# Four modulation rows moved from the front to the branches and the output projection

### What is the reference?

```python
def second_block(x, c, w_ada, b_ada, ...):
    mod = jax.nn.silu(c) @ w_ada[l] + b_ada[l]
    shift1, scale1, gate1, shift2, scale2, gate2 = jnp.split(mod[:, None, :], N_MOD, axis=-1)
    h = rms_norm(x, norm1_gain[l]) * (1 + scale1) + shift1
    x = x + gate1 * mixing_sublayer(h, w_in[l], ...)   # ends with y @ w_out
    h = rms_norm(x, norm2_gain[l]) * (1 + scale2) + shift2
    x = x + gate2 * swiglu(h, w_ffn_in[l], w_ffn_out[l])
```

### Which lines change?

The front forms rows 0 to 7 only: the same four on VectorE, and 16 slabs instead of 32 on TensorE. The mixer's projection forms rows 8 to 15. Rows 16 to 19 are summed on VectorE in 32 pieces of 512 KB, which GpSimd's queue loads into three buffers, later two; the pieces stand after the low parts of slabs 39 to 70 counted from the first gate slab (48 is the first branch slab, 64 the first of the output projection): two a slab from 40 to 46, one every second slab in the branches, one a slab in the output projection. TensorE then adds up the partitions in four products, VectorE adds the bias, and GpSimd's queue stores the rows and loads them back on all partitions. The third block of gates is read back into the place of the first, after that has been used.

```diff
-        ROWS_S5 = 12
+        ROWS_S5 = 8
...
-        FOLD_AT = {6: 0, 23: 1}
+        FOLD_AT = {7: 0, 23: 1}
...
+                        if x in FOLD_AT:
+                            fold_pair(FOLD_AT[x])
                         for n in range(ADA_BEFORE[x], ADA_BEFORE[x + 1]):
                             r, j = divmod(n, 4)
-                            if x in FOLD_AT and n == ADA_BEFORE[x + 1] - 1:
-                                fold_pair(FOLD_AT[x])
                             modulate_slab(pe, place_of["ada", ROWS_DVE + r, j], ROWS_DVE + r, j, 5, n == 0,
...
-        sg = [view(pool[:, at_:at_ + 3 * TT * NB], [3, TT, NB]) for at_ in (0, 3 * TT * NB, T2_at)] + [last_gates]
+        sg = [view(pool[:, at_:at_ + 3 * TT * NB], [3, TT, NB]) for at_ in (0, 3 * TT * NB, 0)] + [last_gates]
...
+        scale_homes = [place.take(2 * NB) for _ in range(2)] + [staged]
+        SCALE_PIECES, LAST_STAGED = OB // 2 * KD, 23
+        scale_home = [h % 3 if h <= LAST_STAGED else h % 2 for h in range(SCALE_PIECES)]
...
+        scale_after = [39] + [n for n in range(40, 47) for _ in range(2)] + [47] + list(range(48, 64, 2)) + [63]
+        scale_after += list(range(64, 71))
...
-                gate_loads(sp, 44)
+                gate_loads(sp, B0 + 6)
+                sp.wait_ge(s_free_bank, 3)
                 read_back(2)
                 gate_loads(sp, B0 + 4 * OB)
...
-                sp.wait_ge(s_free_bank, 6)
+                sp.wait_ge(s_free_bank, 9)
                 sp.dma_start(mix_gate, mods[2].partition_broadcast(P)).then_inc(s_mg, 16)
...
+            @block.gpsimd
+            def _(g):
+                for h in range(SCALE_PIECES):
+                    pair, k = divmod(h, KD)
+                    if scale_before[h] >= 0:
+                        g.wait_ge(s_ad, PIECES_FROM + scale_before[h] + 1)
+                    elif scale_home[h] == 2:
+                        g.wait_ge(s_spill, 16 * SPILLED)
+                    c0_ = (FIRST_BRANCH + 2 * pair) * NB
+                    g.dma_start(scale_homes[scale_home[h]], w_ada[k * P:(k + 1) * P, c0_:c0_ + 2 * NB])\
+                     .then_inc(scale_landed(h)[0], 16)
...
+                def scale_rows():
+
+                    pe.wait_ge(s_ad, PIECES_FROM + SCALE_PIECES)
+                    pe.wait_ge(s_free_bank, 3 * OB)
+                    for i in range(4):
+                        last = nc.tensor.matmul(ps[5][32 * i:32 * i + 32, :], ones[:, 0:32],
+                                                scale_sums[i // 2][:, i % 2 * NB:(i % 2 + 1) * NB], start=True, stop=True)
+                    last.then_inc(s_at, 1)
...
+                        if (b, j) == (2, 0):
+                            scale_rows()
...
+                def scale_pieces(n):
+                    for h in range(SCALE_PIECES):
+                        if scale_after[h] == n:
+                            pair, k = divmod(h, KD)
+                            part, c, into = scale_homes[scale_home[h]], condition[:, k:k + 1], scale_sums[pair]
+                            dve.wait_ge(*scale_landed(h))
+                            if k == 0:
+                                ins = v.tensor_scalar(into, part, c, None, ALU.mult)
+                            else:
+                                dve.wait_ge(s_ad, PIECES_FROM + h)
+                                ins = v.scalar_tensor_tensor(into, part, c, into, ALU.mult, ALU.add)
+                            ins.then_inc(s_ad, 1)
+
+                def lows_and_pieces(end):
+                    for n in range(at["DVE"], end):
+                        gate_lows(dve, n + 1)
+                        scale_pieces(n)
...
-                        gate_lows(dve, B0 + 4 * nb + 6)
+                        lows_and_pieces(B0 + 4 * nb + 6)
...
                     else:
                         low_part(dve, gw)
+                        scale_pieces(B0 + 4 * OB)
                     gate(nb, 2)
...
                     low_part(dve, gw + m)
+                    scale_pieces(B0 + 4 * OB + m)
...
+                    if m == 11:
+                        dve.wait_ge(s_moved, moved_from + 16 * OB)
+                        dve.wait_ge(s_at, 3)
+                        v.tensor_tensor(scale_stage, scale_stage, ps[5][:, :], ALU.add).then_inc(s_mba, 1)
+                    if m == 14:
+                        dve.wait_ge(s_rows, 32)
+                        dve.wait_ge(s_moved, moved_from + 16 * (2 * OB + 1))
                         then(v.tensor_scalar(norm_scale, norm_scale, 1.0, None, ALU.add))
-                    if m == 11:
+                    if m == 15:
                         then(v.tensor_tensor(norm_gain, norm_gain, norm_scale, ALU.mult))
```

More of the change, by code:

```diff
@@ L203, in build @@
         FIRST_FFN = ROWS - OB
-        ROWS_MIX = FIRST_FFN - FIRST_LATER
+        ROWS_MIX = 8
+        FIRST_BRANCH = FIRST_LATER + ROWS_MIX
+        assert FIRST_FFN - FIRST_BRANCH == OB == 4
         ADA_BEFORE = [x * 4 * ROWS_PE // (3 * SC) for x in range(3 * SC + 1)]
@@ L1344, in build @@
         s_free = sem("rows_used")
-        s_row = [sem(f"row_gathered{i}") for i in range(GB)]
+        s_row = [sem(f"rows_landed{i}") for i in range(GB)]
         s_gl, s_w = sem("gelu_done"), sem("expert_weights")
@@ L1381, in build, with later_step @@
         assert low_of_step(2 * len(later) - 1) < s5_.n - 3
-        def later_step(dve, n, k0, slabs, into):
+        def later_step(dve, n, k0, slabs, into, between=0):
             h, k = divmod(n, 2)
@@ L1391, in later_step @@
             else:
-                dve.wait_ge(s_ad, n)
+                dve.wait_ge(s_ad, n + between)
                 ins = nc.vector.scalar_tensor_tensor(into, part, c, into, ALU.mult, ALU.add)
@@ L1436, in _ @@
                 bias_rows, mod_rows = [x.rearrange("(r c) -> r c", c=NB) for x in (a["b_ada_2"][0], mod)]
-                sp.dma_start(mod_b[0:ROWS, :], bias_rows).then_inc(s_mb, 16)
+                sp.dma_start(mod_b[0:FIRST_LATER, :], bias_rows[0:FIRST_LATER]).then_inc(s_mb, 16)
                 for i in range(2):
@@ L1460, in _ @@
                     issue(sp, MIX, m, g0 + m)
-                    if m == SLOTS - 1:
-                        sp.dma_start(mod_rows[0:FIRST_LATER], mod_b[0:FIRST_LATER, :]).then_inc(s_mb, 16)
                     if m == SLOTS:
@@ L1842, in mix_rows_ready @@
                     dve.wait_ge(s_msum, 1)
-                    v.tensor_tensor(mod_b[0:ROWS, :], mod_b[0:ROWS, :], ps[6][0:ROWS, :], ALU.add).then_inc(s_mba, 1)
+                    v.tensor_tensor(mod_b[0:FIRST_LATER, :], mod_b[0:FIRST_LATER, :], ps[6][0:FIRST_LATER, :], ALU.add).then_inc(s_mba, 1)
                     dve.wait_ge(s_mba, 1)
@@ L2305, in _ @@
                 act.wait_ge(s_wa, 80)
-                act.wait_ge(s_mb, 32)
                 nc.scalar.copy(wah, wa).then_inc(s_wh, 1)
@@ L3395, in build, with scale_landed @@
         ffn_bias = prod_[:, 1, :]
+        place = Places(pool, T2_at)
+        scale_sums = [place.take(2 * NB) for _ in range(2)]
+        scale_homes = [place.take(2 * NB) for _ in range(2)] + [staged]
+        SCALE_PIECES, LAST_STAGED = OB // 2 * KD, 23
+        scale_home = [h % 3 if h <= LAST_STAGED else h % 2 for h in range(SCALE_PIECES)]
+        scale_before = [max([x for x in range(h) if scale_home[x] == scale_home[h]], default=-1)
+                        for h in range(SCALE_PIECES)]
+        scale_after = [39] + [n for n in range(40, 47) for _ in range(2)] + [47] + list(range(48, 64, 2)) + [63]
+        scale_after += list(range(64, 71))
+        assert len(scale_after) == SCALE_PIECES and scale_after[LAST_STAGED] < 64 == B0 + 4 * OB
+        scale_stage = ytmp[:, 0, :]
+        PIECES_FROM = 2 * len(later)
+        def scale_landed(h):
+            i = scale_home[h]
+            return s_row[i], 16 * (2 * TT * HK // GB + scale_home[:h + 1].count(i))
+        s_moved, moved_from = s_row[3], 16 * (2 * TT * HK // GB)
         def gate_row(b):
@@ L3433, in _ @@
                 sp.wait_ge(slabs_used, gw)
-                sp.dma_start(norm_scale, mods[4].partition_broadcast(P)).then_inc(s_rows, 16)
                 sp.dma_start(norm_shift, mods[3].partition_broadcast(P)).then_inc(s_rows, 16)
@@ L3443, in _ @@
                     for h in later_at.get(m, ()):
-                        sp.wait_ge(s_ad, 2 * (len(later) + h - HALVES + 1))
+                        sp.wait_ge(s_ad, 2 * (len(later) + h - HALVES + 1) + SCALE_PIECES)
                         sp.dma_start(gate_halves[h % HALVES], ada_half(*ffn_rows[h])).then_inc(s_al[h % HALVES], 16)
@@ L3460, in _ @@
                 sp.wait_ge(s_st, 16 * (OB + 1))
+            @block.gpsimd
[9 more added lines that the diff above has]
+                     .then_inc(scale_landed(h)[0], 16)
+                g.wait_ge(s_y, OB)
+                g.wait_ge(slabs_used, gw)
+                for i in range(4):
+                    c0_ = (FIRST_BRANCH + i) * NB
```

(32 more changed lines are left out.)

### What does the profiler show before the change?

One profiled execution on the slowest core, in us unless ns is written; L12 is line 12 of the kernel. 1 busy time (PEld: TensorE's weight loads), 2 busy tenths in 40 slices (PEclk: granted clock), 3 DMA queues, 4 the chain that ended last, 5 costly groups with the idle time before them and its releaser, 6 DMA issues. The chain is left out here.

```text
span 3432.6 us, 27009 instructions
## 1 busy us (share of the span) xinstructions
PE 2592.8 (76%) x10283; PEld 1785.4 (52%) x10283; DVE 2540.2 (74%) x2570; ACT 838.3 (24%) x802; POOL 1114.3 (32%) x654
## 2 busy tenths in 40 slices
PE   9999999616051500035658999999999999999999
PEld 4444774202020200012226888788788788888887
DVE  5998757889999999986776786779666544444565
ACT  2002331100000110000003333455433443333333
POOL 6550008787877688876560000000000000000000
PEclk9999999857585855558778999999999999999999
DMA  8895569999999999999997997455656555555775
GB/s 289 305 326 193 179 232 409 401 422 419 422 419 417 407 422 422 421 422 422 422 421 261 325 323 269 136 167 165 217 191 246 171 191 189 187 192 185 269 266 186
DMA packets 326004, 1023.37 MB, mean 298 GB/s; under 512 B 33784, under 2 KB 34312, under 8 KB 259212
## 3 DMA queue, kind: packets, MB, share of 16 engines
q1 hardware_dynamic: 251996, 484.97, 41.4%
q0 software_dynamic: 73904, 537.04, 37.8%
HBM read 1015.08 MB, written 6.86 MB: 298 GB/s over the span
## 5 line engine op out<-in xcount | busy, mean ns | idle before, releaser
L408 DVE TENSOR_TENSOR slab_low<-ring,slab_high 128x2048 fp32r<-128x2048 f32 x220 | 504.3, 2292 | 490.2 <-ACT slab_high L401 490.1
L401 ACT CAST slab_high<-ring 128x2048 fp32r<-128x2048 f32 x284 | 542.2, 1910 | 893.1 <-PE bank L387 716.3
L2051 POOL DMA_INDIRECT pool<-in_peer_u,pool x237 | 491.3, 2073 | 294.9 <-DVE pool L1775 185.5
L1825 DVE CUSTOM_DVE_ANT_0 pool<-pool,nat 128x2048 f32<-128x2048 f32 x234 | 532.6, 2291 | 43.7 <-DMA pool<-in_peer_u,pool 42.3
L385 PE MATMUL bank<-slab_high,left_high 128*128 128x512 f32 x1408 | 551.8, 392 | 9.1 <-DVE res L1863 4.2
L386 PE MATMUL bank<-slab_low,left_high 128*128 128x512 f32 x1408 | 549.5, 390 | 0.0
L387 PE MATMUL bank<-slab_high,left_low 128*128 128x512 f32 x1408 | 549.4, 390 | 0.0
L2624 PE MATMUL bank<-pool,causal 128*128 128x512 f32 x296 | 191.4, 807 | 426.9 <-ACT causal L2266 323.0
L1836 DVE SCALAR_TENSOR_TENSOR res<-pool,res 128x2048 f32<-128x2048 f32 x169 | 397.3, 2351 | 105.6 <-DMA pool<-in_peer_v,pool 91.8
L2051 POOL DMA_INDIRECT pool<-in_peer_v,pool x242 | 396.9, 1640 | 210.4 <-PE bank L2624 107.0
L2624 PEld LDWEIGHTS bank<-pool,causal 128*128 128x128 f32 x296 | 74.3, 262 | 543.0 <-issue 377.2
(11 more groups left out here) (647 smaller groups left out, 3407.5 us busy)
## 6 DMA issues: line engine op xcount, KB each, us to landing
ring<-in_w_in SPq DMA_DIRECT2D x141, 1024.0 KB, 5.2
ring<-in_w_ffn_in SPq DMA_DIRECT2D x88, 1024.0 KB, 5.0
ring<-in_w_ffn_out SPq DMA_DIRECT2D x44, 1024.0 KB, 5.2
nat<-in_w_ada SPq DMA_DIRECT2D x68, 512.0 KB, 5.6
ring<-in_w_out SPq DMA_DIRECT2D x32, 1024.0 KB, 5.1
left_scratch<-in_w_ada SPq DMA_DIRECT2D x60, 512.0 KB, 5.7
ring<-in_w_ada SPq DMA_DIRECT2D x23, 1024.0 KB, 6.6
pool<-in_w_ada SPq DMA_DIRECT2D x9, 1024.0 KB, 8.4
```

Source lines behind the costliest of these rows:

```text
L401: nc.scalar.copy(high[:, n % PARTS], ring[:, g % SLOTS]).then_inc(high_done, 1)
L408: eng.tensor_tensor(dst, ring[:, g % SLOTS], high[:, n % PARTS].bitcast(F32), ALU.subtract)\
L1825: v.tensor_tensor_reduce(out=row, in0=row, in1=nat[:, t, :], scale=1.0, scalar=0.0, op0=ALU.mult, op1=ALU.add, accum_out=actv[:, t, m:m + ...
L2051: g.indirect_dma_start(dst, None, a[table][0], bass.IndirectOffsetOnAxis(idx[:, t, n:n + 1], 0))\
```

### How long did it take before?

| what | value |
|---|---|
| time, median of 3 | 3428.97 us |
| span of the profiled execution | 3432.6 us |
| busy share PE, DVE, ACT, POOL | 76%, 74%, 24%, 32% |
| DMA rate, highest of the 40 slices | 422 GB/s |
| modulation pieces (`nat<-in_w_ada`), 512 KB | 5.6 us from issue to landing |
| output projection slabs (`ring<-in_w_out`), 1024 KB | 5.1 us from issue to landing |

### What was predicted before the run?

VectorE was taken to set the pace in the front's S5 chunks, TensorE later. 3429.0 us, minus 2 front, plus 1 projection change, 1 products and 1 late piece, gave about 3430 us, range 3424 to 3439.

### Faster or slower?

The edit hardly moved the run time (+0.16%).

| | before | after |
|---|---|---|
| median of 20 runs | 3431.15 us | 3437.20 us |
| range of the 20 runs | 3428.52 to 3438.03 us | 3434.83 to 3439.73 us |
| ratio after / before | | 1.0016, 95% interval 1.0010 to 1.0022 |
| span of the profiled execution | 3432.6 us | 3433.1 us |

The change makes the kernel slower by 5.5 us (0.0016 x 3431.15; by the interval 3.4 to 7.5 us). The ratio is that of the record and not the quotient of the two medians, which lie 6.05 us apart; microseconds against before are worked out from the ratio here unless medians are named. The spans of the two profiled executions differ by 0.5 us only: each is one execution, and the 20 runs of before alone lie 9.5 us apart. The profiled execution of after took 3434.83 us, the fastest of its 20; that of before, with a span of 3432.6 us, was longer than a run near the median of before (3431.66 us, span 3429.9 us).

What follows compares the result with a forecast made beforehand.

Steps and rivals of the forecast that it cites:

- VectorE sets the pace of the S5 chunks, so slabs taken from TensorE turn into waiting: Front: VectorE keeps its 32 pieces and sets the pace, so the 16 dropped slabs of 1.06 us turn mostly into waiting.
- About 2 us remain as a gain, one slab ahead of the chunks and one behind them: Front: two dropped slabs lie on the path, 1.06 us before the first S5 inputs and about 1 us after the last chunk.
- Two pieces fit into VectorE's 3.15 us of waiting a slab: Later slabs of about 5.44 us: two pieces, 2.70 us, fit VectorE's wait before each low part if their data is there.
- Late pieces cost 1 us now and then: Later stages, where VectorE sums the moved rows: 1 us added to the sum for an occasional late piece.
- The products that spread the rows cost 1 us: TensorE: the products that spread the four rows add about 1 us, by the 1.06 us of a modulation slab.
- The piece at the change to the output projection costs 1 us: Change from branches to output projection: slack is only 0.22 us, so the piece may delay a gate and low part 1 us.
- The rival: Slabs with two pieces: VectorE waits 1.5 us for pieces in each of seven, giving about 3440 us; slower had chance 0.17.

### Why the forecast had the right size and partly wrong reasons

The forecast was 3430 us, 3424 to 3439, most likely within 0.2% of before; measured are 3437.2 us and 0.16% more. The range held, but the sum behind it came out at plus 1 us, and 5.5 us (3.4 to 7.5) were measured. That both forecasts held is partly luck: the interval of the ratio reaches beyond 0.2%, and the time that filled the range came by another way than the one that the forecast gave for a slower time. Of the 7.2 us between 3430 and 3437.2, 2.2 us are the base: the sum started from 3429.0 us, the median of three runs, and 20 runs of the kernel before have a median of 3431.15.

**Main cause.** Loads of the moved rows delay weight slabs. At the gates' end, from about 2435 us on, the queue that loads the slabs (SyncE's) reads back two blocks of stored gates (1536 KB each), and the change lets 19 piece loads of 512 KB run beside them and the slabs until 2500 us. In that stretch the slabs took 9.9 us from issue to landing instead of 5.0 (medians), two of them were not there when ScalarE wanted to split them, and TensorE, which sets the pace there, fell back by 2.25 us in one trace. In another of the same part of the program it fell back by 4.06 us, mainly because there the granted clock fell too, to 0.73 from 2465 to 2470 us. With each piece buffer loaded only once, and all sums and products kept, the ratio to before fell from 1.0016 to 1.0004, and TensorE fell back by 0.05 us only. With all loads kept and the sums on VectorE cut to 16 of 1024 columns the ratio was 1.0020. With the read-backs cut to 24 KB and all piece loads kept, no slab was late at the gates' end; with the read-backs and no pieces none was either. So it takes both there, the read-backs and the pieces. The same happened once more, and smaller, at the start of the output projection, where other reads open the stage.

**Step by step.**

- *VectorE sets the pace of the S5 chunks, so slabs taken from TensorE turn into waiting.* Right. TensorE's work went down, VectorE stayed at 29.65 to 29.76 of 30 us, and the wait of TensorE before the last S5 outputs grew from 1.89 to 9.62 us.
- *About 2 us remain as a gain, one slab ahead of the chunks and one behind them.* Wrong in the second half. The slab ahead did bring its 1 us: VectorE's wait before its first chunk fell from 7.90 to 6.90 us. The step took the work behind TensorE's wait at its old length. After the 9.62 us of waiting the granted clock from 270 to 300 us was 0.83 instead of 1.00, and the outputs began at the lower of TensorE's two levels, 1.2 GHz: 3.45 us instead of 1.87. That ate the 1 us of the slab behind and some of the one ahead: in five traces with the new front 12.8 to 13.5 us pass from VectorE's last release of TensorE to the stage's last copy, in two with the old front 12.4. The stage ended at 303.17 us, before at 302.91, a difference within the scatter of single executions. With the new front and no pieces at all the ratio was 1.0001; with the old front and the new rest it was 1.0018.
- *Two pieces fit into VectorE's 3.15 us of waiting a slab.* Right as to VectorE's time: at 1.28 us a piece and with each buffer loaded once TensorE fell back by 0.05 us only at the gates' end.
- *Late pieces cost 1 us now and then.* The step that failed. The sum asked whether the pieces would be late, and counted neither the read-backs nor what the loads do to the slabs. VectorE did wait for pieces, 6.1 us in all (4.2 and 1.9), but the kernel pays for late slabs: 2.25 us at the gates' end, and 4.06 us where the clock fell as well.
- *The products that spread the rows cost 1 us.* Right: the four of them take 1.06 us in the trace, and TensorE is 1.2 us later behind them.
- *The piece at the change to the output projection costs 1 us.* About right for VectorE's part: the third slab of the output projection starts 1.2 us later with full sums and 0.2 us later with sums of 16 columns. Two things were not in the sum. The kernel before itself waits 4.87 us there for a slab, behind four reads of 1024 KB (a norm's gain and modulation rows); the changed kernel issues three of them there, and the kernel without pieces, which has no such wait, gained 1.1 us. With all the loads a slab there waited again, 3.69 us in the changed kernel. Together, the changed kernel lost 0.5 us there against before.
- *The rival: 3440 us, through 1.5 us of waiting for pieces in each of seven slabs, at about 385 GB/s.* The limit was named rightly, the transfers, and 373 GB/s were measured from 2440 to 2500 us. The victim was wrong, and it was two slabs and not seven.

**The sum again, from the traces.** Front 0.3 (within the scatter), late slabs 2.3 to 4.1, change to the output projection 0.5, products 1.2: 4.3 to 6.1 us, beside 5.5 measured. Between the front and the gates' end, where the change touches little, the profiled execution after was 3.8 us shorter than the one before (304.95 to 2435.42 us against 304.70 to 2439.01 us), which hides the loss in the spans. In the other five traces of changed kernels, alike in that stretch, it is 2130.7 to 2133.5 us (2130.5 and 2134.3 in these two), so most of the 3.8 us is the scatter of single executions; whether the change has a part in the rest isn't shown, and the kernel without pieces, at 1.0001, shows no gain from it.

The Trainium skill says on the page "DMA: Bandwidth & Descriptors", section "Issuing engines are not separate DMA queues", that transfers started from different engines end up on the same 16 DMA engines and interleave. The traces agree: beside the read-backs, pieces issued by GpSimd raised the landing time of slabs issued by SyncE from 5.1 us (no pieces) to 9.9 us.

### What carries over to other kernels?

Before moving loads into a stage with DMA time to spare, look at what else starts in the same microseconds, and ask which transfer is needed first: here the price fell on the slabs, which had the least lead, and not on the loads that were added. Work taken from an engine that isn't the limit becomes waiting, and if it is TensorE, price the products behind a longer wait at the lower clock, as here after 9.6 us. An average rate that fits (here 263 GB/s before, 373 after, over 60 us) says nothing of the first 20 us (363 before, 403 after).

### What did the runs show of the hardware?

- TensorE's clock: the wait of 1.4 to 1.9 us before the last S5 outputs (two traces with the old front) left it at the higher level, and the outputs took 1.07 us for 16 records. A wait of 9.6 us (all traces with the new front) brought the lower one, and they took 1.93 to 1.94 us; the granted clock from 290.66 to 292.34 us was 0.50. This cost about as much as the dropped slab brought. At the gates' end a wait of 2.13 us in one trace was followed by a granted clock of 0.73 from 2465 to 2470 us, while waits of up to 1.2 us there in the changed kernel left it at 1.00.
- The transfers of the two issuing queues got in each other's way: from 2440 to 2500 us the DMA engines were at a share of 1.00 with 373 GB/s after and 0.74 with 263 GB/s before. The pieces of 512 KB landed in 6.7 us meanwhile (median); the slabs of 1024 KB, issued behind the read-backs in the same queue, took 9.9 us, and the two that came right behind them 14.4 and 15.4 us. With the read-backs cut to 24 KB the slabs took 5.7 us beside as many pieces, and with the read-backs and no pieces 5.1 us.
